# mLSTM gates made beside the projection, jobs on two sets of PSUM banks, a third weights tile, and the output projection begun beside the last job's tail

## What was changed

- The gates (log sigmoid, running sums and maxima over the tokens, in both directions) are made by ScalarE and VectorE in steps between the units of the value and output-gate projections; TensorE transposes them after the first unit of q and k, and ScalarE alone takes them out of the bank. VectorE makes one tap of the long convolution instead of two beside each of the four output-gate units, and an intermediate copy goes.
- The context part of the end of the convolution gets banks and a scratch tile of its own. TensorE goes on to mLSTM's first offsets once the last bank that it needs has been read.
- The jobs of mLSTM gather in banks 0, 4, 5 and 1, 6, 7 in turn; scores use banks 2 and 3; `WT` is three tiles instead of two, counted through over all jobs.
- The first two units of the output projection begin before the last job's tail: in layer 0 all eight tiles of the contraction for x, in layer 1 seven of the eight. The rest follows behind the tail.
- Some tiles move to other places, among them the constants, whose later part is written over by `MC` in the second block.

```diff
+    SETS = [(0, 4, 5), (1, 6, 7)]
+    def num_at(i, o):
+        return bank[SETS[i % 2][o // 3]][:, o % 3 * VW:(o % 3 + 1) * VW]
+    def made_at(jobs2, i, ji):
+        order = [(x, y) for x, (_, sources) in enumerate(jobs2) for y in range(len(sources))]
+        return order, order.index((i, ji))
...
+    def conv31_room(t0):
+        return (2, 3, tmpf[:, 2:4, :]) if t0 else (0, 1, CT)
...
-            stage_units(("qk", l), HH, HL)
+            unit(ids["qk", l][0], HH, HL)
+            gates(l)
+            stage_units(("qk", l), HH, HL, begun=1)
...
+        def conv31_finish(l, t0, nt):
+            mean, var, room = conv31_room(t0)
+            pe.wait_ge(DVE.sem, DVE.at("taps", l))
+            if t0 == 0:
+                pe.wait_ge(ACT.sem, ACT.at("vf", l, TT // P - 1))
+            for j in range(2):
+                m = pe.matmul(bank[mean][:, 0:nt], ones[:], CA[:, j, t0:t0 + nt], start=j == 0, stop=j == 1)
+            m.then_inc(PE.sem, PE.tick("c31_mean", l, t0))
+            yield
+            yield
+            for j in range(2):
+                pe.wait_ge(ACT.sem, ACT.at("c31_sq", l, t0, j))
+                m = pe.matmul(bank[var][:, 0:nt], ones[:], room[:, j, 0:nt], start=j == 0, stop=j == 1)
+            m.then_inc(PE.sem, PE.tick("c31_var", l, t0))
+            yield
 
...
         def gates(l):
-            for x, name in enumerate(("gates", "limits")):
+            pe.wait_ge(ACT.sem, ACT.at("o_out", l))
+            for x, (name, tile) in enumerate((("gates", GI), ("limits", GM))):
                 for b in range(TT // P):
                     for d in range(2):
-                        at = (2 * b + d) * MH
+                        at = ((x * TT // P + b) * 2 + d) * MH
                         if b == 0:
                             pe.wait_ge(DVE.sem, DVE.at(name, l, d))
-                        m = pe.transpose(bank[6 + x][:, at:at + MH], GI[:, 2 * x + d, b * P:(b + 1) * P],
+                        m = pe.transpose(bank[ids["o", l][-1] % SLOTS][:, at:at + MH], tile[:, d, b * P:(b + 1) * P],
                                          ident[0:4, 0:4])
-                m.then_inc(PE.sem, PE.tick(("gs", "fs")[x], l))
+            m.then_inc(PE.sem, PE.tick("fs", l))
...
         def offsets(l, i, parts):
 
+            if i >= 2:
+                pe.wait_ge(DVE.sem, DVE.at("yt", l, i - 2))
             for d in range(2):
-                if i:
-                    pe.wait_ge(ACT.sem, ACT.at("bc", l, i - 1, d))
                 for h, q0, nt, c0 in parts:
-                    m = pe.matmul(bank[6 + d][:, c0:c0 + nt], k_("sel")[0:4, h * P:(h + 1) * P], MC[:, d, q0:q0 + nt],
+                    m = pe.matmul(bank[SETS[i % 2][1 + d]][:, c0:c0 + nt], k_("sel")[0:4, h * P:(h + 1) * P], MC[:, d, q0:q0 + nt],
                                   start=True, stop=True)
                 m.then_inc(PE.sem, PE.tick("bc", l, i, d))
...
-                    if i and ji == 0 and d == 0:
-                        pe.wait_ge(DVE.sem, DVE.at("yt", l, i - 1))
+                    if ji == 0 and d == 0:
+                        pe.wait_ge(ACT.sem, ACT.at("bc", l, i, 1))
+                        if i >= 2:
+                            pe.wait_ge(DVE.sem, DVE.at("y_g", l, i - 2))
+                    w = WT[made_at(jobs2, i, ji)[1] % 3]
                     for o, tb, h, q0, nt, c0 in products_of(ji, d):
-                        m = pe.matmul(num_at(o), WT[:, ji % 2, d, c0 + tb * P:c0 + (tb + 1) * P],
+                        m = pe.matmul(num_at(i, o), w[:, d, c0 + tb * P:c0 + (tb + 1) * P],
...
-            if i:
-                pe.wait_ge(DVE.sem, DVE.at("y_g", l, i - 1))
             pe.wait_ge(DVE.sem, DVE.at("yn", l, i))
             for tb in range(4):
-                m = pe.transpose(bank[3][:, tb * P:(tb + 1) * P], YT[:, i % 2, tb, :], ident)
+                m = pe.transpose(bank[SETS[i % 2][0]][:, tb * P:(tb + 1) * P], YT[:, i % 2, tb, :], ident)
             m.then_inc(PE.sem, PE.tick("yn", l, i))
...
-            pe.wait_ge(DVE.sem, DVE.at("gs", l))
-            pe.wait_ge(ACT.sem, ACT.at("fs", l))
+            for t0, nt in parts2(ctx):
+                pe.wait_ge(ACT.sem, ACT.at("c31_rs", l, t0))
+                pe.wait_ge(ACT.sem, ACT.at("four", l, t0, 1))
             jobs2, tail = mlstm_jobs(ctx), None
             offsets(l, 0, jobs2[0][0])
             for i in range(len(jobs2)):
                 rounds(*([tail] if tail else []), mlstm_main(l, i, jobs2))
                 tail = mlstm_tail(l, i)
+            begin_out(l, ctx, len(jobs2) - 1)
             rounds(tail)
+        def begin_out(l, ctx, i):
+            pe.wait_ge(DVE.sem, DVE.at("lo", ("conv31", l), 0 if ctx else TC, 1))
+            pe.wait_ge(DVE.sem, DVE.at("lo", ("four", l), 0 if ctx else TC, 1))
+            pe.wait_ge(DVE.sem, DVE.at("lo", ("mlstm", l), i - 1))
+            for u in ids["out2", l][0:AHEAD]:
+                pe.wait_ge(DVE.sem, DVE.at("w_lo", u))
+                pe.wait_ge(units[u - SLOTS].by.sem, units[u - SLOTS].by.at("evict", u - SLOTS))
+                products(u, range(KD) if ctx else [0, 1, 2, 4, 5, 6, 7], HH, HL, True, ctx, None, [0])
+        def finish_out(l, ctx, i):
+            pe.wait_ge(DVE.sem, DVE.at("lo", ("mlstm", l), i))
+            for n, u in enumerate(ids["out2", l]):
+                if n >= AHEAD:
+                    unit(u, HH, HL)
+                elif ctx:
+                    products(u, range(KD), HH, HL, True, True, None, [1])
+                else:
+                    products(u, [3], HH, HL, False, True)
 
         def block2(l):
             ctx = l < DEPTH - 1
             project(l)
             pe.wait_ge(ACT.sem, ACT.at("evict", ids["qk", l][-1]))
-            rounds(fourier(l, ctx), conv31_finish(l, ctx))
-            gates(l)
+            rounds(fourier(l, ctx), *(later(0 if t0 else 7, conv31_finish(l, t0, nt)) for t0, nt in parts2(ctx)))
             mlstm(l, ctx)
-            pe.wait_ge(DVE.sem, DVE.at("lo", ("mlstm", l), len(mlstm_jobs(ctx)) - 1))
-            stage_units(("out2", l), HH, HL)
+            finish_out(l, ctx, len(mlstm_jobs(ctx)) - 1)
             for j, (t0, nt) in enumerate(parts2(ctx)):
...
+            values, made = [value(l, i) for i in range(4)], gates(l)
             for i in range(4):
                 next(values[i])
                 if i:
                     next(values[i - 1])
+                next(made)
...
+                if n == 1:
+                    gates_by_token(l)
...
             act.wait_ge(DVE.sem, DVE.at("g16", l))
             for j in range(4):
-                act.dma_start(GI[:, j // 2 + 2 * (j % 2), :], GR[4 * j:4 * j + 4, :]).then_inc(
+                act.dma_start((GI, MC)[j % 2][:, j // 2, :], GR[4 * j:4 * j + 4, :]).then_inc(
                     gates_in.sem, gates_in.tick(*(("gates", l) if j == 3 else ()), by=16))
+            yield
             act.wait_ge(gates_in.sem, gates_in.at("gates", l))
-            rounds(gate_direction(l, 0), gate_direction(l, 1))
+            for d in range(2):
+                act.activation(GM[:, d, :], MC[:, d, :], ACTF.Abs).then_inc(ACT.sem, ACT.tick("g_abs", l, d))
+            yield
+            for d in range(2):
+                act.wait_ge(ACT.sem, ACT.at("g_abs", l, d))
+                act.activation(GM[:, d, :], GM[:, d, :], ACTF.Exp, scale=-1.0).then_inc(
+                    ACT.sem, ACT.tick("g_exp", l, d))
+            yield
+            for d in range(2):
+                act.wait_ge(ACT.sem, ACT.at("g_exp", l, d))
+                act.activation(GM[:, d, :], GM[:, d, :], ACTF.Ln, bias=ones[0:4, 0:1]).then_inc(
+                    ACT.sem, ACT.tick("g_ln", l, d))
+            yield
+        def gates_by_token(l):
+            u, n = ids["o", l][-1], TT // P * 2 * MH
             act.wait_ge(PE.sem, PE.at("fs", l))
-            act.activation(FS[:].rearrange("p b d h -> p (b d h)"), bank[7][:, 0:TT // P * 2 * MH], ACTF.Exp,
-                           scale=-1.0).then_inc(ACT.sem, ACT.tick("fs", l))
+            act.copy(GS[:].rearrange("p b d h -> p (b d h)"), bank[u % SLOTS][:, 0:n]).then_inc(ACT.sem, ACT.tick())
+            act.activation(FS[:].rearrange("p b d h -> p (b d h)"), bank[u % SLOTS][:, n:2 * n], ACTF.Exp,
+                           scale=-1.0).then_inc(ACT.sem, ACT.tick("evict", u))
...
+                order, at = made_at(jobs2, i, ji)
                 for d in range(2):
                     act.wait_ge(ACT.sem, ACT.at("bc", l, i, d))
-                    if ji >= 2:
-                        act.wait_ge(PE.sem, PE.at("num", l, i, ji - 2, d))
-                    elif i:
-                        act.wait_ge(PE.sem, PE.at("num", l, i - 1, len(jobs2[i - 1][1]) - 2 + ji, d))
+                    if at >= 3:
+                        act.wait_ge(PE.sem, PE.at("num", l, *order[at - 3], d))
                     for h, q0, nt, c0 in parts:
                         lo, hi_ = span(sources[ji], nt, d)
```

(157 more changed lines are left out.)

44 lines of the change are left out of this document (14 added, 30 removed).

## The program it belongs to

```python
def mlstm_mixer(zx, zc, w_qk_conv, b_gate, g_norm, need_ctx):
    # both streams, forwards and backwards; the state of the context goes on into x
    ...
    yx = mlstm_out(hx_f + fl(hx_b), zx[..., O_OFF:G_OFF], g_norm)
def mlstm_chunked(...):
    ...
        bcum = jnp.cumsum(lfc, axis=-1)
        D = bcum[..., :, None] - bcum[..., None, :] + lic[..., None, :]
        m_t = jnp.maximum(a, jnp.max(D, axis=-1))
        S = jnp.einsum('bhld,bhsd->bhls', qc, kc) * jnp.exp(D - m_t[..., None])
        num = w_inter[..., None] * jnp.einsum('bhed,bhld->bhle', C, qc) + jnp.einsum('bhls,bhse->bhle', S, vc)
        h = num / jnp.maximum(jnp.abs(den), jnp.exp(-m_t))[..., None]
def mlstm_out(h, o_pre, g):
    hn = ((h - mu) * lax.rsqrt(var + EPS)).transpose(0, 2, 1, 3).reshape(b_, t_, h_ * hd)
    return hn * g * jax.nn.sigmoid(o_pre)
def conv_module(z, w_dw, b_dw, g_ln, b_ln):
    u = a * jax.nn.sigmoid(gt)
    u = dwconv(u, w_dw) + b_dw                      # 31 taps
    return jax.nn.silu(layernorm(u, g_ln, b_ln))
def token_mixers(...):
    zx, zc = hx @ w_in, hc @ w_in
    def merge(z, ym):
        yf = fourier_mix(z[..., F_OFF:C_OFF])       # FFT over tokens and channels
        yv = conv_module(z[..., C_OFF:P_IN], w_dw, b_dw, g_conv_ln, b_conv_ln)
        return jnp.concatenate([ym, yf, yv], axis=-1) @ w_out
def second_block(...):
    for l in range(DEPTH):                          # DEPTH = 2; need_ctx for l = 0 alone
        out_x, out_c = token_mixers(hx, hc, ...)
        x = x + mx[2] * rmsnorm(out_x, g_post_mix[l])
        x = x + mx[5] * rmsnorm(sq_relu_mlp(...), g_post_mlp[l])
```

## Baseline

| | |
|---|---|
| time, median of 3 | 4232.32 us (4229.09 to 4234.43) |
| profiled execution | 4212.57 us, span 4211.3 us |
| PE busy | 3767.0 us (89%) |
| PE weight load busy | 3087.7 us (73%) |
| DVE busy | 2337.1 us (55%) |
| ACT busy | 1453.7 us (35%) |
| chain that ended last | PE 83%, DVE 8%, ACT 6%, DMA 2%, issue 1% |
| granted TensorE clock, mean | 0.942 |

### One profiled run, no edit

How to read it: one execution, slowest core, us unless ns; L and a number is a source line. 1 busy time by engine, 2 the same in 40 slices (tenths; PEclk the granted TensorE clock), 3 DMA queues, 4 the chain that set the end, 5 groups by cost and what they waited for, 6 DMA issues and landing times.

```text
span 4211.3 us, 45751 instructions
## 1 busy us (share of the span) xinstructions
PE 3767.0 (89%) x18548; PEld 3087.7 (73%) x18548; DVE 2337.1 (55%) x3907; ACT 1453.7 (35%) x2261; POOL 85.9 (2%) x124
## 2 busy tenths in 40 slices
PE   5999988899999999888999996679999969667998
PEld 3888677688878877776887783467888858455886
DVE  5566564488665655636785574445323366445344
ACT  3322452422242235423223424534212252444222
POOL 0000000000000000000000000000000000000000
PEclk8999999899999999989999997889999989888999
DMA  6665210266646633004553120011222212002332
GB/s 223 196 196 157 80 36 1 81 202 192 190 143 195 195 110 100 6 1 150 178 187 105 51 60 31 1 40 51 66 61 66 64 44 78 36 21 65 95 97 84
DMA packets 570833, 414.16 MB, mean 98 GB/s; under 512 B 10848, under 2 KB 535392, under 8 KB 569856
## 3 DMA queue, kind: packets, MB, share of 16 engines
q1 hardware_dynamic: 531680, 269.52, 21.9%
q0 software_dynamic: 32640, 125.84, 8.9%
q10 hardware_dynamic: 6304, 15.89, 1.0%
HBM read 407.95 MB, written 2.10 MB: 97 GB/s over the span
## 4 chain that ended last, share of the span: by engine, by line
PE 83%; DVE 8%; ACT 6%; DMA 2%; issue 1%; ACTq 0%; DVEq 0%
PE bank L450 24%; PE bank L451 24%; PE bank L452 24%; PE bank L889 2%; PE bank L620 1%; PE bank L862 1%; PE bank L804 1%; ACT L959 1%; PE bank L611 1%; ACT L961 1%; DVE OUT L1974 1%; DVE XC L1976 1%; DVE ada_dump L1548 1%; PE bank L536 1%; DVE WL L1530 0%
## 5 line engine op out<-in xcount | busy, mean ns | idle before, releaser
L450 PE MATMUL bank<-H1H,WH 128*128 128x512 f32 x1856 | 742.5, 400 | 80.5 <-DVE H1L L1599 43.7
L1530 DVE TENSOR_TENSOR WL<-stage,WH 128x1024 fp32r<-128x1024 f32 (+1 forms) x518 | 623.4, 1204 | 258.0 <-ACT WH L952 256.9
L451 PE MATMUL bank<-H1L,WH 128*128 128x512 f32 x1856 | 730.5, 394 | 0.0
L452 PE MATMUL bank<-H1H,WL 128*128 128x512 f32 x1856 | 729.9, 393 | 0.0
L952 ACT CAST WH<-stage 128x1024 fp32r<-128x1024 f32 (+1 forms) x518 | 534.8, 1033 | 554.0 <-DMA stage<-in_w_mlp 250.6
L450 PE MATMUL bank<-HH,WH 128*128 128x512 f32 (+1 forms) x1584 | 565.4, 357 | 43.3 <-DVE HL L1599 27.5
L451 PE MATMUL bank<-HL,WH 128*128 128x512 f32 (+1 forms) x1584 | 561.1, 354 | 0.0
L452 PE MATMUL bank<-HH,WL 128*128 128x512 f32 (+1 forms) x1584 | 559.8, 353 | 0.0
L451 PE MATMUL bank<-GL,WH 128*128 128x512 f32 (+1 forms) x1472 | 545.9, 371 | 0.0
L450 PE MATMUL bank<-GH,WH 128*128 128x512 f32 (+1 forms) x1472 | 545.7, 371 | 0.0
L452 PE MATMUL bank<-GH,WL 128*128 128x512 f32 (+1 forms) x1472 | 545.5, 371 | 0.0
(11 more groups left out here) (371 smaller groups left out, 3797.9 us busy)
## 6 DMA issues: line engine op xcount, KB each, us to landing
ada_w<-in_w_ada POOLq DMA_DIRECT2D x120, 1024.0 KB, 5.5
stage<-in_w_ffn_in SPq DMA_DIRECT2D x176, 512.0 KB, 3.9
stage<-in_w_mlp SPq DMA_DIRECT2D x128, 512.0 KB, 3.7
stage<-in_w_ffn_out SPq DMA_DIRECT2D x64, 512.0 KB, 3.9
stage<-in_w_in SPq DMA_DIRECT2D x46, 512.0 KB, 3.6
stage<-in_w_mix_in SPq DMA_DIRECT2D x40, 512.0 KB, 3.7
stage<-in_w_ffn_out SPq DMA_DIRECT2D x32, 384.0 KB, 3.2
stage<-in_w_mix_out SPq DMA_DIRECT2D x16, 512.0 KB, 5.4
```

What stands on the lines that cost most here:

```text
L450: pe.matmul(out, WH[:, s, k, :], hi[:, k, t0:t0 + nt], start=first and k == ks[0], stop=False)
L451: pe.matmul(out, WH[:, s, k, :], lo[:, k, t0:t0 + nt], start=False, stop=False)
L452: m = pe.matmul(out, WL[:, s, k, :], hi[:, k, t0:t0 + nt], start=False, stop=last and k == ks[-1])
L1530: v.tensor_tensor(WL[:, s, 0:kt], stage[:, s, 0:kt], WH[:, s, 0:kt].bitcast(F32), ALU.subtract).then_inc(DVE.sem, DVE.tick("w_lo", u))
```

## A guess before measuring

TensorE was taken to pace the projections and to wait for the other two engines in the mixer; 55 + 28 + 18 - 8 = 93 us gained gave 4139 us (4110 to 4172).

## On the chip

Run time went down by 2.7%.

The changed kernel takes 4111.92 us (median of 4, 4100.02 to 4115.59) against 4233.38 us before (4229.09 to 4234.96): 121 us less by the medians. The ratio of the runs is 0.9727, with a 95% interval of 0.9708 to 0.9747; on 4233 us that is 107 to 124 us less, 116 us at its middle. The time lies inside the predicted range, at its lower end.

What follows compares the result with a forecast made beforehand.

Steps and rivals of the forecast that it cites:

- The gates' term: Gates of both layers, standing on TensorE's path behind the projections: 28 and 25 us go, plus 2 us by offsets, 55 us.
- offsets beside the end of the convolution: mLSTM's offsets running beside the end of the convolution: 2 us more gained, within the 55 us for the gates.
- The term for the jobs: TensorE's waits in mLSTM's jobs: 17 us less in layer 0 and 11 us in layer 1, 28 us.
- the two sets of banks: mLSTM jobs, layer 0: two sets end most of TensorE's 14.3 us wait for the job before's last bank reading.
- the third weights tile: mLSTM jobs, layer 0: ends perhaps a third of 15.2 us waiting for weights, half of 8.3 us for normalized output.
- The term for the last tail: Between last products and output projection, 13.4 us: two early units fill about 9 us in each layer, 18 us.
- The charge for the projection: Projections of both layers: added gate work and crowded q and k units cost 8 us in TensorE's waits.
- idle time filled one for one: Last tail: two early output-projection units fill about 9 us of TensorE's 13.4 us gap in each layer.
- the taps that are put off into the q and k units: Projections: postponed convolution taps crowd the q and k units, part of the 8 us charged for TensorE's waits.

## Afterwards

### Why the prediction was right

**The main cause.** The gates were a stretch of about 25 us in each layer in which TensorE had nothing to do but 24 small transposes. Made beside the projection, they cost it almost nothing. With the gates alone put back (and the taps with them) the time rose from a ratio of 0.9727 to 0.9868 of the kernel before, about 60 us and half of the whole gain, and the stretch from the first Fourier matmul to mLSTM's first offsets was as before (56.9 and 47.4 us for 57.3 and 47.2). The other half is two limits on the turn from one mLSTM job to the next (0.0097 with one set of banks and two weights tiles together) and the idle time in the last tail (0.0045 with the early units taken away). The three add up to 0.0283, and the whole change is 0.0273.

**The gates' term was 55 us, and is 64.6 us.** The prediction took the gates' own length, 28 and 25 us, and 2 us for offsets beside the end of the convolution. This last step is the one that was too small: before, ScalarE and VectorE began the gates only behind the end of the convolution; with no gates in between TensorE's offsets need not wait for all of that end either, and they start 32.2 and 32.4 us sooner. The stretch from the first Fourier matmul to where the prediction let the gates begin took 29.3 and 21.8 us; now the offsets start after 25.1 and 14.8 us, which is 11.2 us in place of the 2. In layer 1 there is no context part, so its 7.0 us are not owed to the separate banks of the convolution's context part. Whether those banks carry some of layer 0's 4.2 us is open: with the gates put back nothing of them could be seen, and no run takes them away alone.

**The term for the jobs was 28 us, and is 36.1 us.** The prediction counted waits alone, and in these it was near: from the first product to the last TensorE's idle time fell by 16.0 and 15.7 us, 31.7 in all. About 5 us more came because the same matmuls took less time, 83.9 and 67.0 us for 87.9 and 68.1, at a granted clock of 0.91 and 0.94 for 0.84 and 0.89; the prediction had no term for that. The parts of the term were weighted wrongly. The prediction gave most to the two sets of banks and little to the third weights tile. The traces say the opposite: with one set of banks the stretch of the jobs grew by 9.5 and 6.7 us, with two weights tiles by 12.9 and 13.5 us, with both by 22.3 and 20.2. That the total came out near its size is therefore partly luck. The second set ends a wait of 14.2 us in layer 0, but almost half of it goes into waits for weights, 13.2 us for 6.8. The third tile looks small in TensorE's waits and is large in ScalarE's: 38.0 us before the products that free a tile in layer 0, 6.2 us after. The prediction read TensorE's waits alone, and there one wait hid behind the other: with two sets of banks and two weights tiles TensorE waits 23.3 us for weights in layer 0, against 15.2 before. What paces a job is a chain through ScalarE (weights, squares, two table loads), VectorE (normalization, next weights) and back. From one job's output gate to the next, over the first jobs of a layer, it took 25 to 26 us before and takes 20.5 us now.

**The term for the last tail was 18 us, and is 18.9 us;** with the early units taken away 21.7 us came back, 19.2 of them idle time and the rest matmuls at a lower granted clock. The step of the prediction, idle time filled one for one, holds: TensorE's wait for the tail of layer 1 was 10.1 us before, 0.5 us after and 10.0 us with the units behind it.

**The charge for the projection was 8 us, and is 4.5 us,** although VectorE does get 13.3 us more work there in layer 0. Of these 4.5 us, 1.6 us in each layer are the transposes, which now stand in TensorE's chain. The waits that the prediction charged for hardly came: TensorE's idle time in the two projections rose by 1.1 us. The prediction feared the taps that are put off into the q and k units. In the one trace that bears on it, putting them off is right for layer 1 and hardly matters in layer 0: with two taps beside each output-gate unit the projection of layer 1 took 144.3 us instead of 138.8, that of layer 0 170.9 instead of 171.5.

**The sum.** 64.6 + 36.1 + 18.9 less 4.5 and 3.8 us elsewhere are 111.3 us in the traces, where the prediction had 93. About 103 of them are TensorE's idle time, and 8 are its busy time. The medians differ by 121 us; the other 10 us cannot be put down to a place in the second block. The interval of the ratio, 107 to 124 us, has room for both, and the untouched first block alone differs by up to 20 us from one profiled execution to another.

Where the Trainium skill bears on it: the page "PSUM — Partial Sum Buffer" (Engine vs sequencer instructions) says that the queues of ScalarE and VectorE are strictly first in, first out. The trace of the changed kernel agrees: ScalarE had written the next weights at 2636.49 us, and VectorE still finished the normalization of the job before, at 2637.23, and multiplied the weights with the scores at 2637.54. ScalarE's queue fits it too: it wrote those weights at 2635.99, right behind the squares and both table loads.

### What to carry to other kernels

Look for a stretch in which the engine that paces everything has nothing to do, and put its work beside a stage in which the other engines have room; in layer 0, 23 us of extra work beside a projection of about 170 us made it 2.4 us longer, 1.6 us of which are the added transposes. When a pipeline of several engines goes round in turns, read the waits of every engine in it, not only of the busiest: in the traces the third buffer was worth more than the second set of banks, and before the change only ScalarE's waits pointed to it. Where a profiled pair differs in a part that was not touched, cut both at common events before believing the difference, and tell the idle time of the busiest engine from its busy time: the second moves with the granted clock.

### What the runs showed of the hardware

The first block is the same code in all these kernels, and it took from 2371.6 to 2391.7 us in eight profiled executions. The granted clock of one stretch of it, 600 to 800 us, goes with that: 0.91 in the kernel before (2373.6 us in all) and 0.85 in the changed one (2387.9 us); in the other six 0.91, 0.92 and 0.93 stand beside 2379.4, 2373.3 and 2371.6 us, and 0.85, 0.86 and 0.86 beside 2391.7, 2385.3 and 2386.3 us.

```profile
600.00:800.00 200.00, 172.03 (x1230) 143.79 (x1228) 96.38 (x239) 62.77 (x148) 1.43 (x2) 0.91 0.09 30
```

```profile
600.00:800.00 200.00, 174.30 (x1193) 145.96 (x1193) 91.68 (x236) 59.65 (x144) 1.43 (x2) 0.85 0.08 25
```

The first line is of the kernel before, the second of the changed one: the same time, 37 matmuls less done. Over the whole first block the sum is this, before and after:

```profile
0.00:2373.60 2373.60, 2185.57 (x10578) 1787.63 (x10579) 1462.11 (x2403) 817.62 (x1215) 85.94 (x124) 0.96 0.42 131
```

```profile
0.00:2387.90 2387.90, 2203.24 (x10577) 1800.47 (x10578) 1461.49 (x2403) 817.48 (x1215) 86.20 (x124) 0.95 0.42 130
```

TensorE was busy 17.7 us longer for the same matmuls, and the block was 14.3 us longer; VectorE and ScalarE took the same time. So the granted clock of an unchanged stretch differs from one execution to another, and a difference of 15 us between two profiles can be this alone. What makes it differ no run shows.

A table load of ScalarE took 1.28 us everywhere, in all 119 of the changed kernel, and where nothing had to be waited for the next activation began at once: in the chain of layer 1's last tail the load began at 3668.50, the next activation at 3669.79, the second load at 3670.11. The Trainium skill, page "ScalarE: Activation LUTs" (What ACT_TABLE_LOAD costs), has about 1283 ns for the load, with which the trace agrees, and about 1380 ns of drain beside it for every change of set. In this chain there is no room for such a drain: the squares end at 3668.48 and the load starts at 3668.50. The measurement decides.
